# The modulation product moved from TensorE to POOL, the rotation's source to ScalarE, and half mix tiles between the recurrence's products

## The chip, the cores and the metric

One NeuronCore of a Trainium2 chip runs the whole program. The metric is the device time of one execution in microseconds; a kernel is given by the median of its runs. A second number is the span of one profiled execution, from its first to its last instruction. TensorE multiplies matrices into PSUM, VectorE and ScalarE work elementwise on SBUF and PSUM, POOL elementwise on SBUF alone, and SyncE (SP) issues most DMAs.

## What is computed

Two hybrid layers (attention, an RWKV recurrence and retention side by side, then a gated FFN) on 256 tokens of width 1024, and a second block (mLSTM, a long convolution and a mixture of 16 experts). All data are float32.

```python
def hybrid_layer(x, ...):                      # applied twice (DEPTH = 2)
    h = _rms(x) * norm1_g
    aq, ak, av, rw, rq, rk, rv, rg, gates = _split(h @ w_in, IN_SIZES)
    o_a = sliding_window_attention(aq, ak, av, attn_sinks) @ w_attn_o
    o_b = rwkv7_time_mix(rw, ...) @ w_rwkv_o
    o_c = retention(rq, rk, rv, rg) @ w_ret_o
    g = jax.nn.sigmoid(gates).reshape(B, T, N_BRANCH, D)
    mixed = g[:, :, 0] * o_a + g[:, :, 1] * o_b + g[:, :, 2] * o_c
    x = x + mixed @ w_out
    h2 = _rms(x) * norm2_g
    return x + (jax.nn.silu(h2 @ w_ffn_gate) * (h2 @ w_ffn_up)) @ w_ffn_down

def _rotary(x, pos):                           # on rq and rk, 8 heads of 64
    x1, x2 = x[..., :half], x[..., half:]      # half = 32
    return jnp.concatenate([x1 * cos - x2 * sin, x2 * cos + x1 * sin], axis=-1)

def second_block(x, c, w_ada, b_ada, ...):     # behind the two layers, once
    mod = (c @ w_ada[l] + b_ada[l])[:, None, :]
    sh1, sc1, gt1, sh2, sc2, gt2 = jnp.split(mod, 6, axis=-1)
    h = rms_norm(x, g_mix[l]) * (1 + sc1) + sh1
    ...
```

What matters here is that `c @ w_ada` (a vector of 1024 times a matrix of 1024 x 6144, 25 MB) doesn't depend on `x`. Its result is first used in the second block, so it can be computed anywhere in the two layers.

## The kernel before

Activations lie transposed, features on the 128 partitions and 256 tokens along the free dimension. `proj` holds the projections in blocks of 128 features. Weights come through a ring of three slots of 2 MB (`ring`), which SP refills in a fixed order when the slot's last product is done. Most weight products are split in two: ScalarE rounds a slot to `high_*` (`high_weights`, L2459), VectorE takes the rest into `ring_low` (`low_weights`, L2723), and TensorE multiplies both. For each engine the code writes its order out by hand; semaphores (`block_done`, `dve_taken` and others) join them.

One layer runs in this order: projections (with the preparation of the recurrence between them); attention; `rwkv_levels`, which doubles blocks of a triangular inverse in two levels of two pairs of groups; `rwkv_chunk` for tokens 0 to 127 and for 128 to 255; `rwkv_norm_and_retention`; the mix products of the second and third branch; the output product; `ffn` with eleven pairs of gate and up products; and eight down products.

Within the recurrence each step waits for VectorE or ScalarE, and other products are put there to fill TensorE's time:

- `ada(l, n)` (L1884), six for each layer: a slot of `w_ada`, with `cond` (the vector c in one of 64 columns) as the stationary side, in eight products of 512 columns. VectorE adds the row to `mod_rows` (`ada_rows`, L2918 and L2921), and `ada_columns` (L1893) turns the rows into columns of `mod`.
- `mix(l, 0, i, i + 1)` (L1902), four tiles of `o_a @ w_attn_o` between the products of the levels. VectorE multiplies each by its gate (L3087).
- `rotate` (L2198), twice: a permutation matrix moves the halves of each head of rq or rk in PSUM. VectorE multiplies by the sines into `ROT` (L3034), POOL multiplies the source by the cosines (L1850), and VectorE adds (L3036).

POOL does little else: zeroes, and one product for the retention's gate (L1852). Beside the FFN products VectorE runs, per pair of blocks, an addition from PSUM (L3139), another (L3148), the product of gate and up (L3154), a cast to the high part (L2751), the low part (L2754), and `ring_low` of a coming slot.

## Time and profile before

| | us |
|---|---|
| median of 3 runs | 2178.12 (2176.33 to 2178.39) |
| the profiled execution | 2175.79 |
| its span | 2173.9 |
| the two layers | 0 to about 1053 |
| chunk stretch of layer 0, first filler to the last product of Y | 220.10 to 272.86 |
| gate and up products of layer 0 | 343.50 to 472.80 |
| second block | about 1053 to the end |

The page counts an engine as busy while its instructions run; TensorE's matrix products overlap, so their single durations add up to more than the stretch. In the chain of waits the second number is what one piece adds to the path, and in the timeline it is what the instructions last. A timeline row ends, in brackets, with the idle time ahead of it and what ended that. `x16` counts the records that stand in one row; a float32 product leaves two records.

### The profile page before, as it was taken

What the parts mean: (1) busy time and instruction counts of PE and PEld (TensorE: products, weight loads), DVE (VectorE), ACT (ScalarE), POOL (GpSimd) and SP (SyncE); (2) the same over time, 40 slices, a digit from 0 to 9 for tenths busy, and PEclk for the clock granted to TensorE, in tenths of its full rate; (3) what the DMA queues carried; (4) which work ended last, traced back from release to release, by engine and by line L of the source; (5) the groups of instructions that cost most, each with busy time, mean ns of one, the idle gap of its engine ahead of it and who ended that gap; (6) DMA issues with size and microseconds to landing.
All of it is one profiled execution on the core that took longest, in us unless ns stands there. A gap on an engine that the chain in (4) does not pass through costs nothing.

```text
span 2173.9 us, 31021 instructions
## 1 busy us (share of the span) xinstructions
PE 1803.5 (83%) x13580; PEld 1235.2 (57%) x13580; DVE 941.3 (43%) x1331; ACT 556.0 (26%) x636; POOL 30.2 (1%) x23
## 2 busy tenths in 40 slices
PE   8999999999999999999999987665656566666665
PEld 7998788888999878888878742121111111111111
DVE  7787578666778658765587520000000000000000
ACT  4555023444356212443463020000000000000001
POOL 0000000000000010000000000000000000000000
PEclk9999999999999999999999999887888888887888
DMA  8443645656543364556644689999999999999997
GB/s 288 160 155 131 243 154 173 194 153 215 193 157 128 145 262 142 168 181 168 207 152 156 272 343 427 427 427 429 429 428 428 428 428 429 429 429 428 427 428 320
DMA packets 189606, 613.29 MB, mean 282 GB/s; under 512 B 8344, under 2 KB 105145, under 8 KB 164281
## 3 DMA queue, kind: packets, MB, share of 16 engines
q1 hardware_dynamic: 186928, 602.04, 71.1%
q10 hardware_dynamic: 2568, 9.63, 1.3%
q8 instruction: 88, 1.44, 0.3%
q14 instruction: 22, 0.17, 0.0%
HBM read 610.60 MB, written 1.05 MB: 281 GB/s over the span
## 4 chain that ended last, share of the span: by engine, by line
PE 50%; DMA 37%; DVE 9%; ACT 3%; issue 1%; ACTq 0%; SPq 0%; DVEq 0%; PEldq 0%
DMA work<-in_w_down 13%; DMA work<-in_w_up 12%; DMA work<-in_w_gate 12%; PE PS L1998 10%; PE PS L1999 5%; PE PS L1902 3%; PE PS L1980 3%; PE PS L1973 3%; PE PS L1975 3%; PE PS L1102 3%; PE PS L1866 2%; DVE ring_low L2740 1%; PE PS L794 1%; PE PS L1118 1%; PE PS L2012 1%
## 5 line engine op out<-in xcount | busy, mean ns | idle before, releaser
L1102 PE MATMUL PS<-work,proj 128*32 128x512 f32 x1024 | 155.4, 741 | 98.4 <-DMA work<-in_w_up 59.2
L1704 DVE TENSOR_TENSOR proj<-proj,PS 128x512 f32<-128x512 f32 x16 | 11.0, 687 | 495.4 <-PE PS L1102 495.4
L1998 PE MATMUL PS<-x_both,high_f 128*128 128x512 f32 x608 | 210.9, 396 | 0.0
L1999 PE MATMUL PS<-x_both,ring_low 128*128 128x256 f32 x704 | 195.7, 278 | 0.0
L1102 PE MATMUL PS<-ring,proj 128*32 128x512 f32 x768 | 118.5, 748 | 84.3 <-DMA ring<-in_w_up 46.1
L2723 DVE TENSOR_TENSOR ring_low<-ring,high_f 128x4096 fp32r<-128x4096 f32 (+1 forms) x38 | 146.8, 3863 | 26.6 <-ACT high_f L2459 26.5
L1102 PEld LDWEIGHTS PS<-work,proj 128*32 128x32 f32 x1024 | 31.2, 123 | 216.5 <-DMA work<-in_w_up 96.9
L2459 ACT ACTIVATE high_f<-ring 128x4096 fp32r<-128x4096 f32 (+1 forms) x38 | 121.1, 3187 | 114.3 <-PE PS L1999 96.3
L1395 ACT ACTIVATE proj<-PS 128x512 f32<-128x512 f32 x16 | 9.6, 597 | 515.5 <-PE PS L1102 515.5
L1999 PEld LDWEIGHTS PS<-x_both,ring_low 128*128 128x128 f32 x704 | 132.3, 188 | 0.0
L1708 DVE TENSOR_TENSOR proj<-PS,xT 128x512 f32<-128x512 f32 x32 | 20.7, 686 | 251.5 <-PE PS L1118 234.9
L1998 PEld LDWEIGHTS PS<-x_both,high_f 128*128 128x128 f32 x608 | 114.2, 188 | 26.6
L1102 PEld LDWEIGHTS PS<-ring,proj 128*32 128x32 f32 x768 | 23.6, 123 | 173.5 <-DMA ring<-in_w_up 73.5
L1118 PE MATMUL PS<-work,proj 128*32 128x512 f32 x448 | 74.1, 795 | 48.5 <-DMA work<-in_w_down 45.0
L1998 PE MATMUL PS<-hid_both,high_f 128*128 128x512 f32 x308 | 106.9, 392 | 0.0
L1973 PE MATMUL PS<-xh_a,high_a 128*128 128x256 f32 x384 | 92.9, 283 | 0.0
L1975 PE MATMUL PS<-hT_low,high_a 128*128 128x256 f32 x376 | 91.0, 281 | 0.0
L1397 ACT ACTIVATE proj<-PS 128x512 f32<-128x512 f32 x16 | 9.6, 597 | 300.8 <-PE PS L1110 300.8
L1999 PE MATMUL PS<-hid_both,ring_low 128*128 128x256 f32 x308 | 85.9, 279 | 0.0
L1118 PE MATMUL PS<-ring,proj 128*32 128x512 f32 x352 | 54.0, 743 | 36.7 <-DMA ring<-in_w_down 36.7
L1151 PE MATMUL PS<-proj 128*128 128x512 f32 x128 | 62.6, 632 | 22.8 <-DVE proj L1708 22.8
L1973 PEld LDWEIGHTS PS<-xh_a,high_a 128*128 128x128 f32 x384 | 71.8, 188 | 0.1
(556 smaller groups left out, 3535.6 us busy)
## 6 DMA issues: line engine op xcount, KB each, us to landing
ring<-in_w_in SPq DMA_DIRECT2D x73, 1024.0 KB, 7.2
work<-in_w_gate SPq DMA_DIRECT2D x32, 2048.0 KB, 35.6
work<-in_w_up SPq DMA_DIRECT2D x32, 2048.0 KB, 36.1
work<-in_w_down SPq DMA_DIRECT2D x28, 2048.0 KB, 35.9
ring<-in_w_up SPq DMA_DIRECT2D x25, 2048.0 KB, 35.7
ring<-in_w_gate SPq DMA_DIRECT2D x23, 2048.0 KB, 35.8
ring<-in_w_down SPq DMA_DIRECT2D x22, 2048.0 KB, 36.7
ring<-in_w_ada SPq DMA_DIRECT2D x24, 1024.0 KB, 8.5
```

Source lines behind the costliest of these rows:

```text
L1102: mm = nt.matmul(PS[32 * j:32 * j + 32, 2 + n // 4, :], x(k), w[:, F_E * kk + 512 * j:F_E * kk + 512 * (j + 1)], start=(k == 0), stop=(k = ...
L1118: mm = nt.matmul(PS[32 * c:32 * c + 32, 5 - dh, :], HTE[:, P * c + 32 * d:P * c + 32 * (d + 1)], w(D * c + 512 * dh), start=(d == 0), stop ...
L1151: return nt.matmul(PS[:, YB[2 * t + half], :], GE[:, P * t:P * (t + 1)], (YE, YE2)[half], start=False, stop=False, skip_group_check=True)
L1866: mm = nt.matmul(out[o], weight[:, o], moving, start=start, stop=stop)
L1902: mm = nt.matmul(PS[:, bank(l, q), T * b:T * (b + 1)], weight(b, k), moving(k), start=(k == 0), stop=(k == kn - 1))
L1973: nt.matmul(out, h[:, c:c + P], high_x[:, k, :], start=(k == 0), stop=False)
L1975: nt.matmul(out, h[:, c:c + P], low_x[:, k, :], start=False, stop=False)
L1980: mm = nt.matmul(out, w[:, c:c + P], high_x[:, k, :], start=False, stop=(k == kn - 1 and not late))
L1998: nt.matmul(PS[:, at + b, :], h[:, c:c + P], both[:, k, :], start=(k == 0), stop=False, skip_group_check=True)
L1999: mm = nt.matmul(PS[:, at + b, 0:T], w[:, c:c + P], both[:, k, 0:T], start=False, stop=(k == kn - 1), skip_group_check=True)
L2459: na.activation(high(n)[:, w], ring[:, n % RING, w], ACT.Copy).then_inc(high_ready, 1)
L2723: nv.tensor_tensor(ring_low[:, n % RING, c], w, high(n)[:, c].bitcast(F32), ALU.subtract).then_inc(low_dve, 1)
```

## The change

- **Modulation.** `ada`, its slots in the ring and its rows on VectorE are gone. Once the output product of a layer is done, POOL loads `w_ada` into `tri` in twelve parts of 1 MB (4 blocks of 128 rows x 512 columns), two in flight, from its own DMA queue. It multiplies each by the values of c, which lie along the partitions, and adds the blocks up to one sum of 128 x 512 for each of the layer's six column groups (`ADA_SUMS`). Ahead of the first down product TensorE adds the partitions (`modulation_sums`: six products with `one_row`); behind it come the columns, and VectorE adds them to `mod`.
- **Rotation.** ScalarE copies the halves of each head crosswise into `ROT`, 32 rows at a time (`halves_turned`); the table of sines carries the sign. VectorE's rotation moves into the levels, beside the second pair of each.
- **Fillers.** The four tiles of `mix(l, 0, ...)` are cut into eight halves. One takes the place of `ada(0)`, four stand between the products of the levels, and three in the chunks. Where `ada(2)`, `ada(3)`, `ada(4)`, `ada(5)` and the columns stood, nothing stands.
- **Grams.** Heads 2 and 3 come first, and for the second chunk the waits for Y and the state stand behind them.
- A layer has 39 slots instead of 45. Before the next layer writes `tri`, VectorE waits for POOL (`ada_read`).

```diff
-            def ada(l, n):
-                q, s = Q_ADA[n], S_ADA[n] % RING
-                pe.wait_ge(ring_full[s], full(l, S_ADA[n]))
-                taken(l, q)
-                for k in range(KD):
-                    j = 32 * (k % 4)
-                    mm = nt.matmul(PS[j:j + 32, bank(l, q), :], cond[:, k, 32 - n:64 - n], ring[:, s, 512 * k:512 * (k + 1)],
-                                   start=(k < 4), stop=(k >= 4))
+            def modulation_sums(l):
+                pe.wait_ge(ada_read, l + 1)
+                pe.wait_ge(ada_step, 2)
+                for n in range(N_ADA):
+                    j = 32 * (n % 4)
+                    mm = nt.matmul(PS[j:j + 32, 2, :], one_row[:, 32 - n:64 - n], ADA_SUMS[n], start=(n < 4), stop=(n >= N_ADA - 4))
+                mm.then_inc(ada_rows_ready, 1)
...
+            def modulation(l):
+                w = tri[:, :].rearrange("p (k n) -> p k n", n=512)
+                def part_load(n):
+                    c, k = 512 * (N_ADA * l + n // 2), slice(4 * (n % 2), 4 * (n % 2) + 4)
+                    v = io["w_ada_2"][0][:, c:c + 512].rearrange("(k p) n -> p k n", p=P)
+                    pool.dma_start(w[:, k], v[:, k]).then_inc(ada_full, 16)
+                pool.wait_ge(block_done, done(l, Q_FFN - 1))
+                part_load(0)
+                part_load(1)
+                for n in range(2 * N_ADA):
+                    total, at = ADA_SUMS[n // 2], 4 * (n % 2)
+                    k = slice(at, at + 4)
+                    pool.wait_ge(ada_full, 16 * (2 * N_ADA * l + n + 1))
+                    in_order(pool.tensor_tensor(w[:, k], w[:, k], cond[:, k, 32:33].broadcast_to([P, 4, 512]), ALU.mult))
+                    in_order(pool.tensor_tensor(w[:, at:at + 2], w[:, at:at + 2], w[:, at + 2:at + 4], ALU.add))
+                    if at:
+                        in_order(pool.tensor_tensor(total, total, w[:, at, :], ALU.add))
+                        ins = pool.tensor_tensor(total, total, w[:, at + 1, :], ALU.add)
+                    else:
+                        ins = pool.tensor_tensor(total, w[:, at, :], w[:, at + 1, :], ALU.add)
+                    in_order(ins)
+                    if n + 2 < 2 * N_ADA:
+                        part_load(n + 2)
+                pool.sem_inc(ada_read, 1)
...
+            def halves_turned(n):
+                at = (B_RQ, B_RK)[n]
+                if n:
+                    act.wait_ge(rot_out, 1)
+                for c in range(0, P, 32):
+                    f = c + 32 if c % HD == 0 else c - 32
+                    ins = na.activation(ROT[c:c + 32, :, :], proj[f:f + 32, at:at + HB, :], ACT.Copy)
+                ins.then_inc(rot_ready, 1)
...
+                modulation_sums(l)
                 split_product(l, Q_DOWN, S_DOWN, lambda b, k: P * k, HID_H, HID_low, FB, 1, last_at=11 * l + 10, low_at=11 * l + 11)
+                modulation_columns(l)
```

In the rows that follow, line numbers are those of the kernel they come from. TensorE at the end of the levels and in chunk 0, before: L1866 are the recurrence's own products, L1902 a mix tile, L1884 `ada(1)`, L2198 a `rotate`.

```order
L1866 MATMUL PS<-work,tri 64x64 x16
L1902 MATMUL PS<-proj,ring 128x256 x8
L1866 MATMUL PS<-work,tri 64x64 x32
L1902 MATMUL PS<-proj,ring 128x256 x8
L1866 MATMUL PS<-work,tri 64x64 x16
L1866 MATMUL PS<-work 64x64 x16
L1884 MATMUL PS<-ring,cond 32x512 x8
L1866 MATMUL PS<-work 64x64 x16
L2198 MATMUL PS<-proj,con 128x512 x2
```

The same place with the change, where L1907 are the recurrence's products and L2369 half a mix tile:

```order
L1907 MATMUL PS<-work,tri 64x64 x16
L2369 MATMUL PS<-proj,ring 128x256 x4
L1907 MATMUL PS<-work,tri 64x64 x32
L2369 MATMUL PS<-proj,ring 128x256 x4
L1907 MATMUL PS<-work,tri 64x64 x16
L1907 MATMUL PS<-work 64x64 x16
L2369 MATMUL PS<-proj,ring 128x256 x4
L1907 MATMUL PS<-work 64x64 x16
L2369 MATMUL PS<-proj,ring 128x256 x4
```

The full tiles of eight products are halves of four, and the same halves stand where `ada` and `rotate` stood.

TensorE in chunk 1, from the grams' last product (L2162) on, before:

```order
L2162 MATMUL PS<-work 128x256
L1884 MATMUL PS<-ring,cond 32x512 x8
L1866 MATMUL PS<-work 64x64 x32
L2198 MATMUL PS<-proj,con 128x512 x2
L1866 MATMUL PS<-work 64x64 x16
L1884 MATMUL PS<-ring,cond 32x512 x8
```

And with the change (L2198 is here the grams' last product, L2369 the half tile, L2253 the first product for Y):

```order
L2198 MATMUL PS<-work 128x256
L1907 MATMUL PS<-work 64x64 x32
L2369 MATMUL PS<-proj,ring 128x256 x4
L1907 MATMUL PS<-work 64x64 x16
L2253 MATMUL PS<-work 64x128
```

`ada(3)` and `ada(4)` are gone, and nothing stands in their place; `rotate` has become a half tile.

POOL behind the retention's gate product of layer 0, before (the next rows are layer 1's zeroes):

```order
L1850 TENSOR_TENSOR proj<-proj,con 128x1024 x2
L1852 TENSOR_TENSOR work<-proj 128x1024
L1855 ISA
L1837 MEMSET tri 128x2048
L1838 MEMSET tri 128x2048
```

And with the change, `tri` being the part in hand, `proj` the sum:

```order
L1890 TENSOR_TENSOR proj<-proj,con 128x1024 x2
L1892 TENSOR_TENSOR work<-proj 128x1024
L1895 ISA
L1852 DMA tri<-in_w_ada 128x4x512 x2
L1861 TENSOR_TENSOR tri<-tri,cond 128x2048
L1862 TENSOR_TENSOR tri<-tri 128x1024
L1867 TENSOR_TENSOR proj<-tri 128x512
L1852 DMA tri<-in_w_ada 128x4x512
L1861 TENSOR_TENSOR tri<-tri,cond 128x2048
L1862 TENSOR_TENSOR tri<-tri 128x1024
L1864 TENSOR_TENSOR proj<-proj,tri 128x512
L1865 TENSOR_TENSOR proj<-proj,tri 128x512
```

Ten more parts follow in the layer. All of it stands behind the layer's other work on POOL and ahead of the next layer's zeroes.

## Rows read from the trace of the kernel before

**Rows 1.** The page's first line.

```profile
span 2173.9 us, 31021 instructions
```

**Rows 2.** Windows: stretch, us; busy (count) of PE, PEld, DVE, ACT, POOL; clock; DMA.

```profile
220.10:272.86 52.76, 52.75 (x778) 38.76 (x777) 25.08 (x43) 4.20 (x9) 4.75 (x2) 1.00 0.64 238
...
343.50:472.80 129.30, 127.82 (x790) 112.37 (x782) 91.82 (x83) 60.28 (x45) 0.00 (x0) 1.00 0.57 176
740.60:793.37 52.77, 52.76 (x778) 38.78 (x777) 25.07 (x43) 4.20 (x9) 4.75 (x2) 1.00 0.64 239
```

**Rows 3.** Chain of waits: start, added time, engine, written tensor, line.

```profile
220.10 1.85 PE PS L1884 x16
221.96 1.08 PE PS L1866 x32
223.04 3.65 PE PS L1902 x16
...
261.10 1.85 PE PS L1884 x16
...
284.52 1.03 PE PS L1893 x8
```

**Rows 4.** VectorE's timeline, levels to norm: start, duration, operation, idle ahead.

```profile
222.63 1.28 DVE L2936 TENSOR_TENSOR work<-PS,con 128x512 f32<-128x512 f32 x2
...
227.82 0.42 DVE L2944 TENSOR_TENSOR work<-work,PS 128x256 f32<-128x256 f32 x1 [0.40 <-PE PS L1866]
...
256.12 0.85 DVE L2957 TENSOR_TENSOR work<-PS,small 64x256 f32<-64x256 f32 x2
...
258.14 3.86 DVE L2912 COPY_PREDICATED work<-con,PS 128x384 f32<-128x384 uint32 x8 [0.23 <-PE PS L2162]
...
283.69 0.69 DVE L2921 TENSOR_TENSOR work<-PS,work 128x512 f32<-128x512 f32 x1
```

**Rows 5.** ScalarE's timeline in the same stretch.

```profile
247.99 0.66 ACT L2538 ACTIVATE work<-PS 128x256 f32<-128x256 f32 x2 [26.77 <-PE PS L1866]
250.55 0.60 ACT L2540 ACTIVATE work<-PS 128x512 f32<-128x512 f32 x1 [1.90 <-PE PS L1866]
...
289.32 1.02 ACT L2585 ACTIVATE proj<-PS 128x1024 f32<-128x1024 f32 x1 [7.81 <-PE PS L2327]
```

**Rows 6.** POOL's groups, then both engines' timeline beside a quick and a slow operation.

```profile
L1850 POOL TENSOR_TENSOR proj<-proj,con 128x1024 f32<-128x1024 f32 x4 | 9.5, 2374 | 98.9 <-PE PS L2198 98.9
L1852 POOL TENSOR_TENSOR work<-proj 128x1024 f32<-128x1024 f32 x2 | 6.8, 3387 | 42.2 <-ACT proj L2585 42.2
...
252.53 1.23 DVE L3034 TENSOR_TENSOR work<-PS,con 128x1024 f32<-128x1024 f32 x1 [2.35 <-PE PS L2198]
...
290.38 1.23 DVE L3065 TENSOR_TENSOR work<-proj 128x1024 f32<-128x1024 f32 x1 [1.37 <-ACT proj L2585]
290.42 3.39 POOL L1852 TENSOR_TENSOR work<-proj 128x1024 f32<-128x1024 f32 x1 [21.08 <-ACT proj L2585]
```

**Rows 7.** VectorE's lines, 350 to 473: operation, count | busy us, mean ns | idle.

```profile
L2723 DVE TENSOR_TENSOR ring_low<-ring,high_f 128x4096 fp32r<-128x4096 f32 (+1 forms) x11 | 47.3, 4303 | 7.0 <-ACT high_f L2459 6.9
L2754 DVE TENSOR_TENSOR hid_both<-proj,hid_both 128x512 fp32r<-128x512 f32 x11 | 7.6, 692 | 0.4
L3154 DVE TENSOR_TENSOR proj<-proj 128x512 f32<-128x512 f32 x10 | 6.9, 692 | 0.3
L3148 DVE TENSOR_TENSOR proj<-proj,PS 128x512 f32<-128x512 f32 x10 | 6.9, 688 | 29.2 <-ACT proj L2608 29.2
L2751 DVE CAST hid_both<-proj 128x512 fp32r<-128x512 f32 x11 | 4.7, 428 | 0.4
L2754 DVE TENSOR_TENSOR x_both<-hT,x_both 128x2048 fp32r<-128x2048 f32 x1 | 2.3, 2292 | 0.0
```

**Rows 8.** Page, DMA issues (KB, us to landing), and SP's timeline.

```profile
ring<-in_w_in SPq DMA_DIRECT2D x73, 1024.0 KB, 7.2
...
370.86 0.58 SPq L1783 DMA_DIRECT2D ring<-in_w_ffn_up  x1
```

More of the change, by code:

```diff
@@ L179, in layer_constants @@
     half = HD // 2
-    same = p // HD == f // HD
-    c[:, C_PERM:C_PERM + P] = np.where(same & (p == f + half), -1.0, 0) + np.where(same & (p == f - half), 1.0, 0)
     for kv in range(2):
@@ L186, in layer_constants @@
     c[:, C_COS:C_COS + T] = np.tile(np.cos(ang), (P // half, 1))
-    c[:, C_SIN:C_SIN + T] = np.tile(np.sin(ang), (P // half, 1))
+    turned = np.where(p // half % 2 == 0, -1, 1)
+    c[:, C_SIN:C_SIN + T] = np.tile(np.sin(ang), (P // half, 1)) * turned
     for n in range(BASE_LEVEL, LEVELS):
@@ L1856, in _ @@
                 pool.sem_inc(layer_go, 1)
+                modulation(l)
             second_pool(pool)
@@ L2150, in rwkv_grams @@
                     pe.wait_ge(oa_out, 3)
-                else:
-                    pe.wait_ge(rot_out, 1)
-                    pe.wait_ge(y_out, 1)
-                    pe.wait_ge(st_ready, 1)
-                for h in range(HEADS):
-                    bk = 2 + h % 2 + 2 * (h // 2 % 2)
-                    if h >= 4:
-                        pe.wait_ge(gram_taken, 8 * t + h - 3)
+                for i, h in enumerate(GRAM_HEADS):
+                    bk = 2 + h % 2 + 2 * (h // 2 % 2)
+                    if i >= 4:
+                        pe.wait_ge(gram_taken, 8 * t + i - 3)
+                    if t and i == 2:
+                        pe.wait_ge(y_out, 1)
+                        pe.wait_ge(st_ready, 1)
                     o, b = hrow(h), h // 2
@@ L2194, in rwkv_levels @@
                             mm.then_inc(dq_ready, 1)
-            def rotate(at):
-                for b in range(2):
-                    mm = nt.matmul(PS[:, 4 + b, :], perm, proj[:, at + 2 * b:at + 2 * b + 2, :].rearrange("p a b -> p (a b)"), start=True, stop=True)
-                mm.then_inc(rot_ready, 1)
             def rwkv_chunk(l, t):
@@ L2212, in rwkv_chunk @@
                 mm.then_inc(rhs_ready, 1)
-                if t:
-                    rotate(B_RK)
-                else:
-                    ada(l, 1)
+                mix_half(l, 7 if t else 5)
+                if t == 0:
                     pe.wait_ge(qt_ready, GROUPS * (LEVELS - BASE_LEVEL))
@@ L2222, in rwkv_chunk @@
                 if t == 0:
-                    rotate(B_RQ)
-                else:
-                    ada(l, 4)
+                    mix_half(l, 6)
                 pe.wait_ge(u_out, t + 1)
@@ L2335, in rwkv_norm_and_retention, with mix_half @@
                 mix(l, 1, 3, 4)
+            def mix_half(l, n):
+                s, i, b = S_MIX[0] % RING, n // 2, n % 2
+                q = Q_MIX[0][i]
+                if n == 0:
+                    pe.wait_ge(oa_out, 3)
+                    pe.wait_ge(ring_full[s], full(l, S_MIX[0]))
+                if b == 0:
+                    taken(l, q)
+                for k in range(HB):
+                    at = D * k + P * n
+                    mm = nt.matmul(PS[:, bank(l, q), T * b:T * (b + 1)], ring[:, s, at:at + P], proj[:, B_AQ + k, :], start=(k == 0), stop=(k == HB - 1))
+                if b:
+                    mm.then_inc(block_done, 1)
             def mix(l, br, lo, hi):
@@ L2936, in rwkv_levels @@
                             nv.tensor_tensor(W1S[:, 4 * (g % 2):4 * (g % 2) + 4, :], banks(6 + g % 2, 1, 4, P), lm, ALU.mult).then_inc(w1_masked, 1)
-                        i = (lev - BASE_LEVEL) * 2 + pair // 2
-                        mix(l, 0, i, i + 1)
+                        if pair == 0:
+                            mix(l, 0, lev - BASE_LEVEL, lev - BASE_LEVEL + 1)
+                        else:
+                            rotation(l, lev - BASE_LEVEL)
                         for g in (pair, pair + 1):
@@ L2950, in rwkv_chunk @@
                     rwkv_levels(l)
-                    ada_rows(l, 1)
-                    rotation(l, 0)
+                    mix(l, 0, 2, 3)
                     dve.wait_ge(s_ready, 1)
```

94 lines of the change are left out of this document (46 added, 48 removed).

## The prediction, made before the changed kernel had run

> **What bounds the kernel now.** I read four views. First the page: 2173.9 us of span inside a run of 2175.79 us [rows 1]. Then the windows of layer 0, to see which engine is full in the stretches that the change touches [rows 2]. TensorE is busy for 52.75 of 52.76 us in the chunk stretch (220.10 to 272.86) and for 127.82 of 129.30 us beside the gate and up products (343.50 to 472.80), at a granted clock of 1.00 in both. Layer 1's chunk stretch, from 740.60 on, repeats that of layer 0. So before the change every microsecond of filler on TensorE there is on the path, and a new wait of TensorE would be too. The third view is the chain of waits with the timelines of VectorE and POOL, which say what becomes late once filler goes [rows 3 to 5]. The fourth is VectorE's groups beside the FFN products [rows 7], because POOL is to work next to them for the first time.
>
> **The change, part by part (one layer; the kernel has two alike).**
>
> *Levels, 220.10 to 247.57.* The filler `ada(0)`, 1.85 us, becomes half a mix tile. A full tile of 16 records took 3.65 us, so a half is 1.83 [rows 3]: nothing. The four full tiles between the level products become halves: 4 x 1.82 = 7.3 us off TensorE. Is there now a wait? From one pair's first products to the next, TensorE takes 1.08 + 1.83 + 2 = 4.9 us. VectorE has its masks (1.28), its additions (0.42 and 0.41 for each group) and either one product from PSUM (0.69 for 512 columns) or the rotation, two operations of 1.23 [rows 4, 6]: 1.28 + 1.6 + 2.5 = 5.4 us for the rotation's pair. Stepping through it I get about 0.5 us behind at the second pair, made up at the next (1.28 + 1.6 + 0.7), and again behind at the last pair, where chunk 0's first products and its half tile (1.08 + 1.83) cover it. Cost: 0, at most 1.
>
> *The rotation's source.* ScalarE makes ROT in four copies of 32 rows by 1024 columns. Its nearest row is 128 x 1024 in 1.02 us [rows 5]; if rows don't matter that is 4.1 us per half. It starts at 221.2 and ends at 225.3, POOL's product with the cosines (2.37) at 227.7, and VectorE asks at about 230. The second half can start only when the first is used (231.3): 235.4, POOL 237.8, VectorE asks at about 237.5. Cost 0.3, covered again. ScalarE stood idle for 26.77 us there [rows 5], so nobody queues behind it until chunk 0. Were a copy to cost twice as much, the second half would be 4 us late and cost about 2.
>
> *Chunk 0.* `ada(1)` and `rotate` become halves, in products of the same number of columns in all: nothing. `ada(2)` is gone: -1.85.
>
> *Chunk 1.* `ada(3)`, 1.85, stood behind the grams. VectorE's eight masked copies (3.86 us, from 258.14 to 262.00) end 0.90 after the grams' last product (261.10), and now start after the two state products (0.85) [rows 3, 4]. So 1.0 of the 1.85 comes back as a wait: -0.85. `rotate` to half: nothing. `ada(4)` covered ScalarE's copy of U, 0.60 plus the handovers, 0.7: -1.15. Sum so far: -7.3 - 1.85 - 0.85 - 1.15 = -11.15 us.
>
> *Norm and retention, 272.86 to 289.28.* TensorE loses `ada(5)` (1.85) and the columns (1.03) [rows 3], but what is late there is VectorE: reciprocal, spread, products, then the product of Y that the next mix waits for. It loses the row addition, 0.69 [rows 4], and the modulation's small one behind it: only -0.8 follows. **Total of this stage: -12.0 us** (bounds -13.5 and -9).
>
> *Before the down products.* Added: six products of 512 columns in two rounds like `ada`'s eight (1.85), and the columns (1.03): +2.9. VectorE's copy (0.69) is hidden behind the first down block. SP loses twelve loads of 1 MB in all; nothing waited for them.
>
> *POOL's work beside gate and up.* For each of twelve parts it multiplies 2048 columns, adds 1024, and adds 512 once or twice: 6 x (3584 + 4096) = 46,080 columns. POOL's row for 1024 columns is 2374 ns [rows 6], so this is 46,080 / 1024 x 2.374 = **106.8 us**. It starts when the output products end (343.5). The first MB lands some 7 us later (7.2 for such a load [rows 8]). Later loads are issued a part ahead and hidden behind 9 us of work. Issuing twelve DMAs at 0.6 us, as on SP [rows 8], and 42 handovers at 0.1 add about 10. No row shows a DMA from POOL; I bound an issue between 0.4 and 1.5 us. Alone, POOL would end at 343.5 + 7 + 117 = 467.5. TensorE asks for the sums at 472.8. **That is a cover of only 5 us in 129.**
>
> *Is POOL alone there?* Two of its operations, of equal size, differ: 2374 ns and 3387 ns [rows 6]. In the quick one (beside the VectorE row at 252.53) VectorE's neighbour reads PSUM and one SBUF tensor. In the slow one (290.42) VectorE had started 0.04 us earlier on a product with both inputs in SBUF, until 291.61. The surplus is 1.01 us against an overlap of 1.19, both layers alike, while VectorE's operation kept its 1.23. So POOL stood still under it. Beside the FFN products VectorE's operations with two SBUF inputs are `ring_low` (47.3 us), the low parts (7.6 and 2.3) and the products (6.9). The casts (4.7) have the shape of the low parts and take 428 ns against 692, so they too may use more than one way in [rows 7]. In all 68.8 us. About 4 of it lie before POOL has data or after the sums are due, and some 5 of the norm's operations, left out of the rows, come on top: I take 70, and 65 without the casts.
> The Trainium skill, page "SBUF — State Buffer", section "Who interferes with whom", says the same of both kinds: a VectorE operation with two SBUF inputs, or a cast in a two-port mode, and a POOL operation that reads SBUF exclude each other, and whichever started first holds the port for its whole length. By that rule the term is these same 70 us and the sum the one below; without rule and slow row it would be nothing, and the sum rival 3's.
>
> So until the sums the two need 107 + 70 us one after the other, more than the 129 there are. POOL's own handovers then lie under VectorE's turns. End: 343.5 + 7 + 107 + 70 = 527.5, and TensorE is late by 527.5 - 472.8 = **54.7 us**. Part of it will be seen as TensorE's wait at the sums, part as VectorE late with `ring_low` (its spare time per block pair is 2.9 us, 29.2 over ten [rows 7]), since POOL's longest operation, some 4.7 us, can hold it up. The sum is the same.
>
> **The sum.** Per layer -12.0 + 2.9 + 54.7 = +45.6; two layers +91.2. On the profiled execution: 2175.8 + 91.2 = 2267.0. The median of the three runs is 2.3 us above that execution: **2269 us**.
>
> **Rivals.**
> 1. *POOL yields always.* The slow row shows only VectorE first. If VectorE never waits, it keeps its times and POOL also pays its 10 us of issues and handovers in the open: end 343.5 + 7 + 117 + 70 = 537.5, late by 64.7; (64.7 - 9.1) x 2 = +111, **2289 us**; with issues at 1.5 us, 2310. For it: VectorE's unchanged 1.23. Against it: nothing in the trace, since no row has POOL first. By the Trainium skill's section named above, under which the first comer holds, it would be the forecast's 2269.
> 2. *They share.* If a POOL operation loses only half of the overlap, it ends at 343.5 + 7 + 117 + 35 = 502.5, late by 29.7: 2 x (29.7 - 9.1) = +41, **2219 us**. Against it: 1.01 of 1.19.
> 3. *No exclusion; the slow row has another cause* (both of its inputs in `proj`, none in `con`). POOL ends at 467.5, before it is asked for, and the stage's gain stays: 2 x (-12.0 + 2.9) = -18.2, **2160 us**. That decides the sign: it holds as long as POOL needs no more than 129 us. Above that each microsecond counts, in both layers; at 9 more per layer the change is worth nothing. With issues at 1.5 us POOL ends at 478.3, 5.5 late, and it is 2171.
> 4. *The change doesn't give the filler back* (copies of 32 rows dearer, VectorE late in the levels): 2 x 4 us on any of these.
>
> **How the numbers follow.** Forecast 0.50, rival 1 0.25, rival 2 0.08, rival 3 0.15, 0.02 for something else (a lower TensorE clock after a long idle, which no row of this part shows). The first three all say slower: 0.83. Rival 3 gives faster 0.14 and, with its dearest issues, 0.01 within 0.2% (4.4 us, about what a measurement of this kernel can tell from no change); the something else I put there too. The range must hold 0.8, so it runs from below rival 2 to above rival 1 with dear issues: 2205 to 2315. The case of the other sign lies outside it.
>
> **What would show it.** Right: POOL's products of 2048 columns mostly above 4.7 us, some near 9; a wait of TensorE for POOL at the sums or repeated ones for `ring_low`; the stretch from the last output product to the first down product near 184 us instead of 129; the chunk stretch near 41.6 instead of 52.8. Wrong: POOL's products all at 4.7 us (rival 3), `ring_low` always at 4.42 with TensorE waiting once, 65 us (rival 1). The forecast fails first if the 70 us is no sum of turns, that is if POOL and VectorE turn out to overlap in part.

## The result, and the profile after

The changed kernel takes **2253.3 us** (median of 4 runs, 2238.97 to 2259.68) against 2177.9 before (median of 4, 2176.33 to 2178.39): ratio 1.034, 95% interval 1.031 to 1.037. The profiled execution took 2248.6 us with a span of 2246.8, so 72.8 us more than the profiled one of before, 36.4 per layer. Its four runs lie up to 20.7 us apart, those of any other kernel here at most 7.3, so a difference of a few microseconds from it says nothing.

The windows of the changed kernel show where this lies. Columns as in [rows 2]. The first is the chunk stretch, then the stretch from the last output product to the sums of the modulation, in layer 0 and in layer 1.

```profile
220.00:261.50 41.50, 39.69 (x684) 34.28 (x684) 21.92 (x39) 12.63 (x17) 4.75 (x2) 1.00 0.19 69
...
331.90:508.60 176.70, 137.25 (x774) 119.01 (x766) 157.38 (x80) 56.76 (x43) 142.06 (x54) 0.90 0.62 198
893.60:1061.00 167.40, 135.93 (x766) 118.37 (x762) 152.43 (x79) 56.59 (x43) 143.84 (x54) 0.90 0.64 206
```

The output products now end at 331.9 where they ended at 343.5: 11.6 us gained per layer. All that follows is lost beside the gate and up products. The same products in the kernel before ran like this (the stretch of [rows 2] cut where its first down product starts, at 470.03, which is where the sums stand now):

```profile
343.50:470.00 126.50, 125.26 (x770) 110.02 (x763) 90.02 (x80) 57.71 (x43) 0.00 (x0) 1.00 0.57 177
864.00:990.50 126.50, 125.27 (x770) 110.06 (x763) 90.02 (x80) 57.71 (x43) 0.00 (x0) 1.00 0.56 173
```

So the stretch grew by 50.2 us in layer 0 and by 40.9 in layer 1. In layer 0 TensorE stands for 39.4 us instead of 1.2, and its busy time for nearly the same number of records grew by 12.0, at a granted clock of 0.90. What TensorE stood for in 331 to 509 (engine, line, releaser: total, times, longest):

```profile
PE PS L2035 <- DVE proj L3181: 19.3, 6, 5.5
PE PS L2010 <- DVE x_both L2803: 15.1, 1, 15.1
PE PS L2022 <- DVE x_both L2806: 2.3, 1, 2.3
PE PS L2035 <- DVE ring_low L2775: 2.0, 1, 2.0
```

All of it is VectorE being late (a `proj` of L3181 is the small addition that VectorE runs behind each `ring_low`); TensorE never waited for POOL, whose last addition ended at 489.3, 19 us before the sums. The waits are of two kinds: once 17.4 us at the head of the feed-forward (the blocks that need `x_both`), then seven times 1.5 to 5.5 us behind `ring_low` and the small operation after it. The groups of both engines over 330 to 550, columns as in [rows 6, 7]; of POOL the first two are of the whole run:

```profile
L1861 POOL TENSOR_TENSOR tri<-tri,cond 128x2048 f32<-128x2048 f32 x24 | 120.3, 5014 | 0.6
L1862 POOL TENSOR_TENSOR tri<-tri 128x1024 f32<-128x1024 f32 x24 | 89.3, 3721 | 1.9
```

```profile
L2775 DVE TENSOR_TENSOR ring_low<-ring,high_f 128x4096 fp32r<-128x4096 f32 x10 | 61.1, 6114 | 0.1
L2803 DVE CAST hid_both<-proj 128x512 fp32r<-128x512 f32 x11 | 19.9, 1812 | 0.4
L2834 DVE SCALAR_TENSOR_TENSOR hT<-xT,par,work 128x256 f32<-128x256 f32 x8 | 18.1, 2331 | 0.0
L3196 DVE TENSOR_TENSOR proj<-proj 128x512 f32<-128x512 f32 x10 | 17.0, 1700 | 0.3
...
L3190 DVE TENSOR_TENSOR proj<-proj,PS 128x512 f32<-128x512 f32 x10 | 6.9, 687 | 18.8 <-ACT proj L2658 18.8
```

Against [rows 7] the casts went from 428 to 1812 ns, the product from 692 to 1700, `ring_low` from 4.42 to 6.11 us; the operation with one input in PSUM kept its 687. Together VectorE's busy time in the stretch went from 90.0 to 157.4. POOL paid too. How strictly they take turns is seen in the timeline of one `ring_low` and of POOL beside it:

```profile
372.40 8.21 DVE L2775 TENSOR_TENSOR ring_low<-ring,high_f 128x4096 fp32r<-128x4096 f32 x1
```

```profile
372.69 3.63 POOL L1861 TENSOR_TENSOR tri<-tri,cond 128x2048 f32<-128x2048 f32 x1
376.40 6.48 POOL L1862 TENSOR_TENSOR tri<-tri 128x1024 f32<-128x1024 f32 x1
```

POOL's product runs until 376.3 undisturbed; `ring_low` then has its 4.3 us, until 380.6; POOL's addition ends 2.3 us later, which is what it takes alone (2.34). And the eight short operations that write `hT` (two SBUF inputs, 478 ns each and 3.25 us for the eight when undisturbed) took 18.1 us from 342.07 on, 2.33 each, while POOL's own kept their lengths. Looked at one by one, seven of them end 0.3 us behind the end of one of POOL's seven operations of that time, so each waited for one; the eighth, at 349.97, fell beside the issue of a DMA and took 0.47.

```profile
342.21 3.63 POOL L1861 TENSOR_TENSOR tri<-tri,cond 128x2048 f32<-128x2048 f32 x1
345.92 2.43 POOL L1862 TENSOR_TENSOR tri<-tri 128x1024 f32<-128x1024 f32 x1
348.43 1.34 POOL L1867 TENSOR_TENSOR proj<-tri 128x512 f32<-128x512 f32 x1
```

The Trainium skill, page "SBUF — State Buffer", section "Who interferes with whom", says that whichever of the two starts first blocks the other for its whole length. No row of before has POOL first. Here one has: the product of gate and up that VectorE started at 381.24 lay inside POOL's addition, which ended at 382.88, and took 2.19 us where it takes 0.69. And VectorE held when it was 0.75 us ahead: `ring_low` kept its length, and POOL's product took 7.13 us where it takes 3.6.

```profile
381.24 2.19 DVE L3196 TENSOR_TENSOR proj<-proj 128x512 f32<-128x512 f32 x1
386.46 4.41 DVE L2775 TENSOR_TENSOR ring_low<-ring,high_f 128x4096 fp32r<-128x4096 f32 x1
```

```profile
387.21 7.13 POOL L1861 TENSOR_TENSOR tri<-tri,cond 128x2048 f32<-128x2048 f32 x1
```

These agree with the Trainium skill's sentence. The `ring_low` of 372.40 above doesn't, taken by the recorded starts: it stands 0.29 us ahead of POOL's product, beside the issue of POOL's DMA (371.88 to 372.68), and yet ran behind it. Those of 399.47 and 413.91 repeat this with a lead of 0.30 us. Whether the issue of a DMA counts as POOL's turn, or a recorded start comes before the first read, no run shows.

### The profile page after: what moved, and what is told of

Same layout as the page of the kernel before. It is cut to its first block, busy times and chain, and to the rows that moved or that the text cites. A ratio compares the mean times of both kernels' runs of the same rounds, so it can differ in the third digit from the quotient of the medians.

```text
span 2246.8 us, 30721 instructions
## 1 busy us (share of the span) xinstructions
PE 1801.7 (80%) x13396; PEld 1244.7 (55%) x13396; DVE 1065.0 (47%) x1321; ACT 571.3 (25%) x652; POOL 316.4 (14%) x133
## 4 chain that ended last, share of the span: by engine, by line
PE 40%; DMA 36%; DVE 19%; ACT 3%; issue 2%; SPq 0%; ACTq 0%; DVEq 0%; PEldq 0%
DMA work<-in_w_down 12%; DMA work<-in_w_up 11%; DMA work<-in_w_gate 11%; PE PS L2035 5%; DVE ring_low L2775 5%; PE PS L2010 3%; PE PS L2017 3%; PE PS L2036 3%; PE PS L1104 3%; PE PS L2012 2%; PE PS L1939 2%; PE PS L1907 2%; DVE hid_both L2803 2%; DVE hT L2834 2%; PE PS L2369 1%
## 5 line engine op out<-in xcount | busy, mean ns | idle before, releaser
L2035 PE MATMUL PS<-x_both,high_f 128*128 128x512 f32 x608 | 224.3, 412 | 34.5 <-DVE proj L3181 31.7
L2036 PE MATMUL PS<-x_both,ring_low 128*128 128x256 f32 x704 | 201.3, 286 | 0.0
L2775 DVE TENSOR_TENSOR ring_low<-ring,high_f 128x4096 fp32r<-128x4096 f32 (+1 forms) x38 | 174.1, 4581 | 11.0 <-ACT high_f L2499 10.9
L2035 PEld LDWEIGHTS PS<-x_both,high_f 128*128 128x128 f32 x608 | 119.7, 197 | 66.3 <-issue 38.2
L1710 DVE TENSOR_TENSOR proj<-PS,xT 128x512 f32<-128x512 f32 x32 | 20.7, 686 | 260.9 <-PE PS L1120 246.4
L2036 PEld LDWEIGHTS PS<-x_both,ring_low 128*128 128x128 f32 x704 | 138.1, 196 | 0.0
L1861 POOL TENSOR_TENSOR tri<-tri,cond 128x2048 f32<-128x2048 f32 x24 | 120.3, 5014 | 0.6
L1104 PEld LDWEIGHTS PS<-ring,proj 128*32 128x32 f32 x768 | 23.2, 120 | 168.6 <-DMA ring<-in_w_up 72.4
L1862 POOL TENSOR_TENSOR tri<-tri 128x1024 f32<-128x1024 f32 x24 | 89.3, 3721 | 1.9
```

Source lines behind the costliest of these rows:

```text
L1104: mm = nt.matmul(PS[32 * j:32 * j + 32, 2 + n // 4, :], x(k), w[:, F_E * kk + 512 * j:F_E * kk + 512 * (j + 1)], start=(k == 0), stop=(k = ...
L1861: in_order(pool.tensor_tensor(w[:, k], w[:, k], cond[:, k, 32:33].broadcast_to([P, 4, 512]), ALU.mult))
L1862: in_order(pool.tensor_tensor(w[:, at:at + 2], w[:, at:at + 2], w[:, at + 2:at + 4], ALU.add))
L2035: nt.matmul(PS[:, at + b, :], h[:, c:c + P], both[:, k, :], start=(k == 0), stop=False, skip_group_check=True)
L2036: mm = nt.matmul(PS[:, at + b, 0:T], w[:, c:c + P], both[:, k, 0:T], start=False, stop=(k == kn - 1), skip_group_check=True)
L2775: nv.tensor_tensor(ring_low[:, n % RING, c], w, high(n)[:, c].bitcast(F32), ALU.subtract).then_inc(low_dve, 1)
```

## The experiments

All kernels but the rotation's two are the changed kernel with one edit, or two (e9, e11). A ratio is to the kernel before in the same series of runs, whose median was 2175.8 us for e1 to e4, 2177.4 for e5 to e8 and 2175.8 for e9 to e11. "Gap" is the time in which TensorE wasn't busy between the last output product and the sums of layer 0: 39.4 us in the changed kernel, 1.2 in the one before.

**Is it the loads?** (e1) POOL loads its twelve parts and computes nothing (the modulation of both layers is left out; the sums are zeros).

```diff
-                    in_order(pool.tensor_tensor(w[:, k], w[:, k], cond[:, k, 32:33].broadcast_to([P, 4, 512]), ALU.mult))
-                    ... (the additions)
+                        in_order(pool.memset(total, 0.0))
```

> The changed kernel, with POOL loading every part of w_ada but multiplying and adding nothing; the sums are zero, so the modulation is left out of the result. Theory (VectorE and POOL hold a port against each other, and TensorE is late only through VectorE): without POOL's operations ring_low takes 4.42 us each again, the stretch from the last output product to the sums goes from 176.7 back to about 129.5, and the time is 2178 + 2 x (2.9 - 11.6) = about 2161 us. Rival (POOL's loads and their traffic in DMA delay the FFN weights, or TensorE's clock drops for another reason): the stretch stays above 150 us and the time above 2200.

2163.2 us, ratio 0.995 (0.993 to 0.996). In windows:

```profile
331.90:460.50 128.60, 126.25 (x773) 110.35 (x765) 90.04 (x80) 57.60 (x43) 12.56 (x18) 1.00 0.83 272
```

VectorE has its 90.0 us again, at the higher of the clocks and with DMA busier than in the changed kernel (0.83 against 0.62). So the traffic and POOL's issues cost 2.1 us of this stretch at most (128.6 against 126.5), and the time is 2 us above the theory's 2161; the loss is the computing. This run is the base for what follows: the changed kernel is some 90 us slower than it, 45 per layer.

**Is it reading?** (e2) POOL runs memsets of about the same length instead, which read nothing (modulation left out).

```diff
-                    in_order(pool.tensor_tensor(w[:, k], w[:, k], cond[:, k, 32:33].broadcast_to([P, 4, 512]), ALU.mult))
+                    in_order(pool.memset(w[:, k], 0.0))   (three times; the additions alike)
```

> The changed kernel, with each of POOL's products and sums replaced by memsets of the same or slightly greater length (a 128x2048 memset took 1.81 us, and a product of 2048 columns 3.63 us undisturbed), so that POOL is as busy but reads nothing; the modulation is left out of the result. If only POOL's reading collides with VectorE's second SBUF input: ring_low 4.42 us, only the casts (0.43 us undisturbed) are held up, by up to 1.8 us, and the time is 2161 to 2185. If any POOL operation keeps VectorE out: ring_low stays near 6.1 us and the time near 2250.

2164.7 us, ratio 0.995 (0.993 to 0.997), the same as with loads alone. VectorE's groups over 330 to 550:

```profile
L2774 DVE TENSOR_TENSOR ring_low<-ring,high_f 128x4096 fp32r<-128x4096 f32 x10 | 44.2, 4424 | 4.5 <-ACT high_f L2498 4.4
L2802 DVE CAST hid_both<-proj 128x512 fp32r<-128x512 f32 x11 | 10.3, 934 | 0.4
```

`ring_low` is untouched at 4.42 us beside a POOL that is busy for 109.9 of 129.3 us; only the casts are held, 934 ns instead of 428, and that is absorbed: TensorE's gap is 3.3 us. POOL's reads are what collides with two-input operations.

**Would shorter operations on POOL help?** (e3) The same arithmetic in operations of 512 columns, 90 per layer instead of 42.

```diff
-                    in_order(pool.tensor_tensor(w[:, k], w[:, k], cond[:, k, 32:33].broadcast_to([P, 4, 512]), ALU.mult))
+                    for j in range(at, at + 4):
+                        in_order(pool.tensor_tensor(w[:, j], w[:, j], cond[:, j, 32:33].broadcast_to([P, 512]), ALU.mult))
... (the first sums likewise, in two of 512)
```

> The changed kernel with the same arithmetic, but POOL's products and first sums cut to operations of 512 columns each (84 operations for a layer and not 42, the longest 1.3 us alone and not 3.6). If the operation that came first holds the port for its whole length and VectorE's waits are what costs, a VectorE operation now waits at most 1.3 us, not 3.6: TensorE's delay falls to a third or half, time 2185 to 2215. If what counts is the sum of both engines' port time, as my prediction had it, the delay stays or grows with the longer POOL work: 2250 to 2270.

2278.1 us, ratio 1.047 (1.046 to 1.049): **a miss** (2185 to 2215), slower than the change, and 8 us above the range of the sum of turns. VectorE did become earlier (the wait for `x_both` is 7.9 us instead of 15.1), but POOL late:

```profile
342.98 9.47 DVE L2836 SCALAR_TENSOR_TENSOR hT<-xT,par,work 128x256 f32<-128x256 f32 x8
```

```profile
517.46 1.94 PE L1925 MATMUL PS<-proj,one_row 128*32 128x512 f32 x8 [43.37 <-POOLq L1873]
```

The eight short operations now take 1.18 us each instead of 2.33, and POOL's are 1.15 apart at that place (four in 4.61): as before, one operation of VectorE for one of POOL. In return VectorE gets in more often, each entry of a long one holds POOL, and TensorE waits 43.4 us for POOL at the sums. Gap 54.7. This comes near rival 1's picture, a single long wait at the sums, though VectorE isn't free of waits. It shows that the lengths of the instructions move the loss from one engine to the other.

**Where is the damage done, and is it a sum?** (e5) The prediction adds all turns over the stretch and takes what goes beyond it. Its test is half the work: POOL computes the first six of its twelve parts (the rest of each modulation is left out).

```diff
+                    if n < N_ADA:
                         (product and additions)
+                    elif at:
+                        in_order(pool.memset(total, 0.0))
```

> The changed kernel with POOL multiplying and adding only the first six of a layer's twelve parts (all are loaded; the modulation is wrong in its second half). POOL alone needs 48 us for these. By my prediction's sum of turns, 10 us to the first data + 48 + 70 us of VectorE = 128 us, which is less than the 128.6 that the stretch takes without POOL: no delay, 2163 us. If TensorE's lateness can't be made good later in the stretch (VectorE works one slot ahead and no more), half of the 48 us of delay in each layer stays: about 2163 + 2 x 24 = 2211 us.

2216.3 us, ratio 1.019 (1.017 to 1.020). By the sum half the work fits and costs nothing, 2163. It costs 53 us, 59% of the whole loss for half the work. **The sum fails**: what fits by it isn't free. The waits in 320 to 600:

```profile
PE PS L2013 <- DVE x_both L2806: 15.2, 1, 15.2
PE PS L2038 <- DVE proj L3184: 4.1, 3, 2.2
PE PS L2025 <- DVE x_both L2809: 2.3, 1, 2.3
PE PS L2038 <- DVE ring_low L2778: 1.9, 1, 1.9
```

The wait at the feed-forward's head is there in full, as in the changed kernel, although POOL's last product and additions end at 413.5 and VectorE runs undisturbed for nearly all of the 73.6 us after that. TensorE is busy for 70.5 of these, at the full clock, so it had nothing spare with which to make good what it had waited.

**The place** (e6, e9). POOL starts after the feed-forward's third block, when `x_both` is written (12 parts, nothing left out), then the same with half the parts.

```diff
-                pool.wait_ge(block_done, done(l, Q_FFN - 1))
+                pool.wait_ge(block_done, done(l, Q_FFN + 2))
```

> The changed kernel with POOL's start put off from the end of the output products to the end of the third FFN block, behind the norm's chain of short VectorE operations, before which TensorE waited 15.1 us. If each collision costs what it costs then and there, these 15 us go, and POOL, which was done 19 us before the sums were asked for, has the time: 2253 - 2 x 12 = 2225 to 2240 us. If only the sum of turns counts, a later start makes the end later: 2253 to 2275 us.

2255.6 us, ratio 1.037 (1.035 to 1.038), the same as the change. That is **a miss** of my 2225 to 2240 and lies in the range of the sum of turns (2253 to 2275). The trace explains the tie:

```profile
PE PS L1923 <- POOLq L1871: 27.4, 1, 27.4
PE PS L2035 <- DVE proj L3181: 11.4, 5, 3.9
...
PE PS L2010 <- DVE x_both L2803: 0.3, 1, 0.3
```

The 15.1 us for `x_both` are gone, but POOL starts 18 us later (first product at 360.5 instead of 342.2) and TensorE waits for it. Gap 40.1 against 39.4. Here POOL's own length, with its turns, has become the bound, so this run can't tell the place from the sum; the next one makes POOL short.

> The run e5_half_parts (POOL computes only the first six of the twelve parts, the others are loaded and not used, so half of each modulation is left out) with POOL started after the third product block of the feed-forward instead of before the first. e5 lost 53 us against the run with loads alone (2216.3 against 2163.2), 26.6 per layer; its trace has TensorE waiting 15.2 + 2.3 us per layer for x_both, at the feed-forward's start, and about 6 at ring_low and the blocks behind it. Theory A, the place decides (where VectorE has no lead, each turn of POOL is paid; later it has some idle time in each block): the 17.5 us and the slower clock behind them go, 4 to 10 us per layer are left: 2171 to 2183. Theory B, every microsecond of POOL's reading costs the same wherever it lies: 2210 to 2218. Theory C, the sum of turns over the whole stretch: 2163, as it also said of e5, where it failed.

With half the parts POOL's length hardly matters (TensorE waits 0.6 us for it): 2190.2 us, ratio 1.007 (1.005 to 1.009), 26 us below e5 by the start alone. That refutes theories B and C. It is nearest to theory A but 7 us outside its range (2171 to 2183): the remainder is 27 us above the loads-only run.

```profile
PE PS L2038 <- DVE proj L3184: 10.2, 5, 3.8
```

Gap 12.0, plus TensorE's slower clock (0.98 in the stretch). So where VectorE runs one block ahead, the turns still cost, 2 us each of five times, but less. That its lead is shorter than one `ring_low` behind one of POOL's products is my reading, not measured by itself.

**Would spacing help?** (e10, e11) Every second part computed, memsets between, once from the change's start and once from the later one (half of each modulation left out in both).

```diff
+                    if n % 2 == 0:
                         (product and two additions)
+                    else:
+                        for _ in range(5):
+                            in_order(pool.memset(w[:, k], 0.0))
```

> POOL computes six of the twelve parts, but every second one, and in place of the others runs five memsets of 128x2048, which read nothing (half of each modulation is left out). The start is the change's own. POOL's reading is spread over the whole stretch, with some 9 us between one part and the next. Theory A: the wait for x_both at the start stays, perhaps smaller, since the second part's turns are gone (10 to 17 us per layer), and the later ones vanish, since VectorE catches up between: 2190 to 2205. Theory B (each microsecond costs the same): 2210 to 2218. Theory C (sum of turns): 2163.

2207.6 us, ratio 1.014 (1.013 to 1.016), between theory A's range and B's and so in neither. The wait for `x_both` is halved (7.6), since the second part's turns are gone, but three later waits of up to 4.0 us, 8.2 in all, stay. Gap 16.5.

> Both at once: every second part computed and memsets between, started after the third product block of the feed-forward (half of each modulation is left out). Theory A: hardly any wait of TensorE is left, 0 to 4 us per layer: 2163 to 2171. Theory B: 2210 to 2218. If this comes out near 2163, the same reads on POOL are free when they lie where VectorE has a lead and time to catch up, and the change's loss is one of place and density, not of the sum.

2212.8 us, ratio 1.017 (1.015 to 1.019): **a miss** of theory A, and inside theory B's range, though not for B's reason. The memsets between make POOL as long as in the changed kernel, so started later it is late again:

```profile
PE PS L1922 <- POOLq L1870: 12.6, 1, 12.6
PE PS L2034 <- DVE proj L3180: 10.3, 4, 4.3
```

The first row is my design's fault; in layer 1 it is 1.8 us, and without both the time would come to some 2198 us (an estimate: 2212.8 less 12.6 and 1.8), still above e9's 2190. The second speaks against theory A as I had put it: with 9 us between the parts there are still four waits, up to 4.3 us, 10.3 in all against 10.2 in e9, and in layer 1 13.4 against 10.6. Spacing gained nothing here. My reading is that a single part does the harm and VectorE's idle time before the next doesn't undo it; that spaced reads are free anywhere is not shown.

**Take one of POOL's two inputs away** (e7). The product by `tensor_scalar` with a value per partition, four of 512 columns for each part; nothing left out.

```diff
-                    in_order(pool.tensor_tensor(w[:, k], w[:, k], cond[:, k, 32:33].broadcast_to([P, 4, 512]), ALU.mult))
+                    for j in range(at, at + 4):
+                        in_order(pool.tensor_scalar(w[:, j, :], w[:, j, :], cond[:, j, 32:33], None, ALU.mult))
```

> The changed kernel with the same arithmetic, but POOL multiplies by an operation with one tensor and one value per partition (four of 512 columns for a part) and not by two tensors. Unless it is as slow as the product of two tensors (3.63 us for 2048 columns), the four take 2.2 us and POOL's time falls by 12 x 1.4 = 17 us in a layer; each microsecond of POOL's that goes takes half to one from the delay: 2253 - 2 x (8 to 17) = 2219 to 2237 us. If reading through one pointer costs VectorE nothing, more: 2200.

2305.8 us, ratio 1.059 (1.058 to 1.061): **a miss by 70 us**, and the slowest of all. TensorE's waits:

```profile
PE PS L1924 <- POOLq L1872: 69.1, 1, 69.1
PE PS L2011 <- DVE x_both L2804: 1.4, 1, 1.4
```

and POOL's groups, first over 320 to 580, then over 499 to 531, where it is all but alone:

```profile
L1862 POOL TENSOR_SCALAR tri<-tri,cond 128x512 f32<-128x512 f32 x48 | 105.6, 2200 | 3.9
```

```profile
L1862 POOL TENSOR_SCALAR tri<-tri,cond 128x512 f32<-128x512 f32 x11 | 17.2, 1563 | 1.0
```

The half of the theory about VectorE held in the main. The writes of `hT` take 4.02 us where they take 3.25 undisturbed and 18.1 in the changed kernel, and the wait for `x_both` is 1.4:

```profile
342.28 4.02 DVE L2835 SCALAR_TENSOR_TENSOR hT<-xT,par,work 128x256 f32<-128x256 f32 x8
```
But the operation is dear: 1.56 us alone, so 6.3 for a part where the one product of 2048 columns takes 3.6, and beside VectorE it is the one held up, at 2.2. Over twelve parts that is 12 x (6.25 - 3.61) = 32 us of its own length and 48 x (2.20 - 1.56) = 31 of holding. Some of this the changed kernel paid too, in products and additions that were held: POOL's last operation ends at 531.2 instead of 489.3, 42 us later, and TensorE, which comes early now, waits 69. I had priced the operation by its columns.

**The other half of the change, alone** (e4, e8). The kernel before with ScalarE's copies as the rotation's source, the modulation left on TensorE.

```diff
-                for b in range(2):
-                    mm = nt.matmul(PS[:, 4 + b, :], perm, proj[:, at + 2 * b:at + 2 * b + 2, :]...)
-                mm.then_inc(rot_ready, 1)
+                for c in range(0, P, 32):
+                    f = c + 32 if c % HD == 0 else c - 32
+                    ins = na.activation(ROT[c:c + 32, :, :], proj[f:f + 32, at:at + HB, :], ACT.Copy)
+                ins.then_inc(rot_ready, 1)
```

> The kernel before with only the second part of the change: ROT made by ScalarE's copies of 32 rows and the rotation on VectorE in the levels; the modulation product stays on TensorE and fills the gaps. Two of the four mix tiles are cut into halves. TensorE loses the two rotate steps (1.91 us each) in each layer and every gap keeps a filler: 2 x 3.8 = 7.6 us faster than before, 2170 us, ratio 0.9965. If the copies of 32 rows make VectorE late in the levels (my prediction's fourth rival), the gain is 0 to 4 us.

2170.3 us, ratio 0.9975 (0.9966 to 0.9984). The copies:

```profile
221.37 4.25 ACT L2553 ACTIVATE work<-proj 32x1024 f32<-32x1024 f32 x4
```

The next has VectorE's rotation in two pieces, its product beside one pair of the level products, its sum beside another (the edit is against e4; `...` stands for the last sum, behind the levels).

```diff
-                        if pair:
-                            rotation(l, lev - BASE_LEVEL)
+                        if i == 0:
+                            rotation_product(l, 0)
+                        elif i == 1:
+                            rotation_sum(l, 0)
+                        elif i == 3:
+                            rotation_product(l, 1)
...
```

> The version of e4 (modulation on TensorE, rotation's source by ScalarE) with VectorE's rotation cut in two: the product with the sines beside the first and the fourth pair, the sums beside the second pair and behind the levels. In e4 the whole rotation stood beside one pair and TensorE waited some 0.7 us for VectorE at two places in each layer. Expected: 1 us less than e4 in each layer, 2168.5 us, ratio 0.9966 to before. If TensorE was not waiting there, the same as e4.

2169.8 us, ratio 0.997 (0.996 to 0.998). e4 lies 5.5 us below the kernel before of its series (7.6 forecast) and e8 7.6 below that of its own; neither interval holds 1, and the two can't be told from each other. They are the fastest kernels here that compute everything.

## Why the prediction was right, and where its working wasn't

The time, 2269 forecast, is 16 us above 2253.3 and the direction is right. The mechanism, two engines that exclude each other beside a full TensorE, is right too; the way from there to the number isn't, and that it came so near is in part luck. Point by point:

- **Levels to norm, -12.0 per layer.** Measured -11.6. The four 32-row copies were put at 4.1 us and take 4.25. TensorE stands for 1.8 us in the chunk stretch (41.50 less 39.69), at the two places forecast: 0.9 for the masked copies (forecast 1.0) and 0.7 for ScalarE's copy (forecast 0.7). Right.
- **Sums and columns, +2.9.** Two rounds from 508.58 to 510.42, 1.84, and 0.95 for the columns at 518.32. Right.
- **POOL and VectorE exclude each other.** Right, and right for the casts. e2 shows that for the two-input operations it takes POOL's reads, while casts are held by a POOL that only writes as well; the rows of the slow and the quick operation [rows 6] had been enough to see the exclusion, not this. Rival 3 (2160) is near what e1 and e2 measured (2163.2, 2164.7), the kernel without the collision.
- **What would show it: products mostly above 4.7 us, some near 9.** That didn't come. Of the twelve products in layer 0 nine took 3.6 to 3.9 us and three 6.5 to 7.1. The sign for a long stretch came.
- **POOL alone, 106.8 us.** Too high. Of its operations the 2048-column product with the value spread along the row takes 3.6 us, not 4.75; with 2.3 and 1.26 for additions of 1024 and 512 it is 12 x 3.61 + 12 x 2.34 + 18 x 1.26 = 94. These lengths are from e6's last part, where POOL is alone (rows below). The first product came 10.3 us after the start, not 7, since it stands behind the second load's issue, which began only then (8.3 to 8.7 us behind the end of the first in every run with this start).
- **The point at which it is asked for.** I took 472.8; the down products start at 470.03 in that trace, 2.8 us earlier.
- **VectorE's 70 us and the sum of turns: the step that failed in its reasoning.** The sum gave 184 us from the last output product to the sums; the traces have 176.7 and 167.4. But it gave them for another reason. It said POOL would be the last to finish and TensorE would be late by what doesn't fit. POOL finished 19 us early, 157.4 us after the start where the sum has 184, or 174 with the right lengths (10.3 + 94 + 70), and e5 cost 53 us where the sum gives none. Instead VectorE became late in single places, 1.9 us for each short operation at the feed-forward's head (2.33 less 0.48) and up to one POOL operation for each `ring_low`, and TensorE, full before, could give none of it back. Each side paid a part: VectorE was held by 67 us (157.4 less 90.0), POOL by 38 (142.1 less 94 and less the twelve issues' 10). That both losses go back to the same colliding work may be why the totals came out close; no run shows that they had to. In e3 and e6, where POOL does end last, the gap is 54.7 and 40.1.
- **"Part of it as a wait at the sums, part at `ring_low`; the sum is the same."** TensorE's waits were all for VectorE here, and the sum isn't kept: 39.4, 40.1, 54.7 and 72.4 us of gap for the same arithmetic (the change, e6, e3, e7).
- **TensorE's clock.** It had part of the 0.02 for something else. It is 12.0 of the 50.2 us in layer 0 and 10.7 of the 40.9 in layer 1: the granted clock is 0.85 in 331.9 to 400, where the 15.1 us wait lies, and 0.92 from there to 489.5 (1.00 is the upper level, 2.4 GHz; less is a mean with the lower, 1.2 GHz). A product of 512 columns takes 0.40 us at full clock and 0.63 in the slow pieces, such as the one from 382.25 on; the first behind a wait takes 0.47 or, at 439.82 and 484.67, 0.77.

```profile
382.25 0.63 PE L2035 MATMUL PS<-x_both,high_f 128*128 128x512 f32 x1
...
439.82 0.77 PE L2035 MATMUL PS<-x_both,high_f 128*128 128x512 f32 x1 [5.53 <-DVE proj L3181]
...
506.06 0.40 PE L2035 MATMUL PS<-x_both,high_f 128*128 128x512 f32 x1
```

Without the slower products it would have been some 2 x 11 us less at most (an estimate from the two busy times; a faster TensorE might have waited longer for VectorE instead). So my sum had left out a loss of some 11 us per layer and had counted POOL 12.7 us too long (106.8 for 94), and that the two nearly cancel is luck.

POOL's operations alone, in e6:

```profile
496.70 3.61 POOL L1861 TENSOR_TENSOR tri<-tri,cond 128x2048 f32<-128x2048 f32 x1
500.39 2.34 POOL L1862 TENSOR_TENSOR tri<-tri 128x1024 f32<-128x1024 f32 x1
502.81 1.26 POOL L1864 TENSOR_TENSOR work<-work,tri 128x512 f32<-128x512 f32 x1
```

Open: why layer 1's stretch is 9.3 us shorter than layer 0's (167.4 against 176.7). The wait for `x_both` is the same 15.1 there, but those behind `ring_low` sum to 13.2 us in six instead of 21.3 in seven. No run holds fixed how the two engines' instructions fall against each other.

## What to carry to other kernels

Before work is given to an idle engine, find which engine shares its way to SBUF, and what on the path waits for that one; here 94 us of POOL's work in each layer beside VectorE's two-input operations cost 45 us of a TensorE that never waited for POOL. Don't add such turns up over a stretch: where the engine on the path is full, a wait stays lost, so ask at each place how much lead the neighbour has, against the longest single instruction that can stand in its way. Shorter instructions on the guest help the neighbour and make the guest itself late, so split a change of this kind and time its parts: the rotation's half alone, some 6 us of 2176, is the gain that was measured with everything computed.

## What the runs showed of the hardware

- While POOL reads SBUF, a VectorE operation with two SBUF inputs that finds it at work enters only between two of POOL's instructions: 2.33 us on average for a 0.48 us operation beside POOL's mixed 1.3 to 3.6 us ones, 1.18 beside those of 1.15. A VectorE operation that was 0.75 us ahead holds POOL (7.13 us for a product of 3.6); with a lead of 0.3 us beside the issue of POOL's DMA it didn't. A POOL that only writes holds up casts (934 ns instead of 428) and no two-input operation.
- POOL's cost isn't a matter of columns alone: 3.6 us for a product of 2048 columns whose second input is one value spread along the row, 2.34 for an addition of 1024, 1.26 for one of 512, 1.56 for a `tensor_scalar` of 512, which holds VectorE's short two-input operations little (4.0 us for eight, 3.25 undisturbed) but is itself stretched to 2.20.
- POOL's second DMA after an idle time was issued 8.3 to 8.7 us after the end of the first issue; started later in the stretch (e6, e9, e11), 4.9 to 5.1. No run separates what it waits for.
- ScalarE copies 32 rows of 1024 columns in 1.06 us (4.25 for four), about the 1.02 that 128 rows out of PSUM take [rows 5]: fewer rows save nothing.
- The granted clock of the stretch is lower where its gap is longer: 1.00 with 2.3 us (e1), 0.98 with 12.0 (e9), 0.93 with 24.3 (e5), 0.90 with 39.4 (the change), 0.84 with 72.4 (e7). What that costs isn't read from the mean: in the change, with its 15.1 us wait and many short ones, the slower products add 12.0 us to the 39.4, while e7 has a clock of 1.00 until its one long wait begins at 462.3 and only 1.8 us more of TensorE's busy time than before (127.1 against 125.3). Behind that wait the first round of the sums takes 1.93 us, where it takes 1.07 at full clock.
